# Attention steps with the projection's last part ahead of the weighted values, and weighted values released by half of the norm

### What does this kernel compute?

```python
def latent_attention(q, k_lat, v_lat, k_ctx, v_ctx):
    # q (B, S, H, d); keys = context keys ++ latent keys, one softmax
    k_all = jnp.concatenate([k_ctx, k_lat], axis=1)
    v_all = jnp.concatenate([v_ctx, v_lat], axis=1)
...
        s = jnp.einsum('bkgqd,bskd->bkgqs', q_blk, k_all).astype(jnp.float32) * scale
        p = jax.nn.softmax(s, axis=-1).astype(v_all.dtype)
        return jnp.einsum('bkgqs,bskd->bkgqd', p, v_all)
...
        attn = jax.nn.silu(ga) * latent_attention(q, k, v, kc, vc)   # (B, S, ATTN_WIDTH)
        conv = conv_branch(b, cg, hh, gc, conv_w[layer])
        y = jnp.concatenate([attn, conv], axis=-1) @ w_out[layer]
        x = x + gate[:, None, :] * y
...
    return rms_norm(x, final_norm_g)
```

### Which lines change?

The projection's code becomes a function `project` and is called ahead of the weighted values in two kinds of steps: where it holds the eighth and last part, and at p = 2 where it holds a part other than the first. The weighted values go bank by bank: both key chunks for quarters 0 and 1 (bank 4), then for quarters 2 and 3 (bank 5), in place of all four quarters per chunk. At p = 0 the first bank waits for half of the norm, the second for all of it. On VectorE the additions move ahead of `mix`, `fold` and `y_end` of the same step, and ahead of `norm` where the last part falls on p = 0. The 14 folds inside the steps move to other steps. The number and sizes of all operations stay.

```diff
--- before.py
+++ after.py
@@ -328,9 +328,7 @@
         xbuf = (0, 1, 0, 1, 2, 3, 0, 4)
         FIRST = 2
 
-        fold_at = {3: (1, 8), 8: (1, 12), 30: (2, 8), 36: (2, 12), 42: (3, 8), 48: (3, 12)}
-        for k in range(8):
-            fold_at[57 + 6 * k] = (k // 2, k % 2 * 4)
+        fold_at = {3: (1, 8), 6: (1, 12), 20: (2, 8), 23: (2, 12), 40: (3, 8), 44: (3, 12), 53: (0, 0), 56: (0, 4), 60: (1, 0), 63: (1, 4), 70: (2, 0), 73: (2, 4), 77: (3, 0), 80: (3, 4)}
 
 
         early_at, y_at = {}, {}
@@ -348,6 +346,14 @@
             for k, d in enumerate((2, 4, 5, 6)):
                 end_at.setdefault(8 * NP + 5 + blk * 32 + 31 + d, []).append((blk, k))
         late = sorted(i for i in end_at if i >= len(steps))
+
+        def part(i):
+
+            return early_at[i][-1][1] if i in early_at else y_at[i][2] if i in y_at else 0
+
+        def ahead(i):
+
+            return part(i) == 7 or part(i) > 0 and steps[i][1] == 2
 
         def gate_rows(j):
             return gate_bc[:, j * 256:j * 256 + 256]
@@ -598,15 +604,16 @@
             def pv(i):
                 it, p = steps[i]
                 g = iters[it][1] // 4
-                if p == 0:
-                    if it > 0:
-                        e.wait_ge(*vec_on("on", it - 1))
                 e.wait_ge(*act_exp(i))
-                for c in range(2):
-                    ch = 2 * p + c
-                    for q in range(4):
-                        r = e.matmul(o_bank(q // 2)[:, q % 2, :], PT[i % 4][:, c * 512 + q * 128:c * 512 + q * 128 + 128],
-                                     V[:, ch, g, :], start=ch == 0 and q % 2 == 0, stop=ch == NCHUNK - 1 and q % 2 == 1)
+                for j in range(2):
+                    if p == 0 and it > 0:
+                        e.wait_ge(*vec_on("on" if j else "half", it - 1))
+                    for c in range(2):
+                        ch = 2 * p + c
+                        for q in (2 * j, 2 * j + 1):
+                            r = e.matmul(o_bank(j)[:, q % 2, :], PT[i % 4][:, c * 512 + q * 128:c * 512 + q * 128 + 128],
+                                         V[:, ch, g, :], start=ch == 0 and q % 2 == 0,
+                                         stop=ch == NCHUNK - 1 and q % 2 == 1)
                 r.then_inc(pe_pv.up(i))
 
             def turn(it):
@@ -626,19 +633,7 @@
             e.wait_ge(*act_gc("silu", 7, 1))
             scores(0)
             e.wait_ge(*vec_cv("b", 7, 1))
-            for i in range(len(steps)):
-                it, p = steps[i]
-                if i + 1 < len(steps):
-                    scores(i + 1)
-                if p == 0 and it > 0:
-                    pv(i - 1)
-                elif p == 2:
-                    pv(i - 2)
-                    pv(i - 1)
-                elif p > 2:
-                    pv(i - 1)
-                if p == 4 and it > 0:
-                    turn(it - 1)
+            def project(i):
                 for n, j in early_at.get(i, ()):
                     c, blk = n // 4, 4 + n % 4
                     if n % 4 == 0 and j % 4 == 0:
@@ -663,6 +658,24 @@
                         r = y(blk, c, kc, 7, kc == 8, kc == 7)
                     if j == 7:
                         r.then_inc(pe_y.up(blk, c))
+
+            for i in range(len(steps)):
+                it, p = steps[i]
+                if i + 1 < len(steps):
+                    scores(i + 1)
+                if ahead(i):
+                    project(i)
+                if p == 0 and it > 0:
+                    pv(i - 1)
+                elif p == 2:
+                    pv(i - 2)
+                    pv(i - 1)
+                elif p > 2:
+                    pv(i - 1)
+                if p == 4 and it > 0:
+                    turn(it - 1)
+                if not ahead(i):
+                    project(i)
             pv(len(steps) - 1)
 
 
@@ -1232,7 +1245,8 @@
                 for q in range(4):
                     r = stt(on[it % 2][:, q, :], o_bank(q // 2)[:, q % 2, 0:128], rc[it % 2][:, q:q + 1],
                             bias_v[:, g, :], ALU.mult, ALU.add)
-                r.then_inc(vec_on.up("on", it))
+                    if q % 2:
+                        r.then_inc(vec_on.up("on" if q == 3 else "half", it))
 
             def mix(it):
                 t, h = iters[it]
@@ -1267,14 +1281,8 @@
             e.wait_ge(*vec_gate(7))
             for i in range(len(steps)):
                 it, p = steps[i]
-                if p == 0 and it > 0:
+                if p == 0 and it > 0 and part(i) < 7:
                     norm(it - 1)
-                if p == 4 and it > 0:
-                    mix(it - 1)
-                if i in fold_at:
-                    fold(*fold_at[i])
-                for blk, k in end_at.get(i, ()):
-                    y_end(blk, k)
                 for n, j in early_at.get(i, ()):
                     if j == 7:
                         e.wait_ge(*pe_early(n))
@@ -1291,6 +1299,14 @@
                         e.wait_ge(*vec_y("sq", *divmod(blk * 4 + c - 1, 4)))
                     stt(ytmp[:], x, 1.0, x, ALU.mult, ALU.mult, accum_out=ss4[blk % 2][:, c:c + 1]).then_inc(
                         vec_y.up("sq", blk, c))
+                if p == 0 and it > 0 and part(i) == 7:
+                    norm(it - 1)
+                if p == 4 and it > 0:
+                    mix(it - 1)
+                if i in fold_at:
+                    fold(*fold_at[i])
+                for blk, k in end_at.get(i, ()):
+                    y_end(blk, k)
             norm(15)
             for j in late:
                 for blk, k in end_at[j]:
```

### What did one profiled run look like?

One profiled execution on the slowest core, in us unless ns is written; L12 is line 12 of the kernel. 1 busy time (PEld: TensorE's weight loads), 2 busy tenths in 40 slices (PEclk: granted clock), 3 DMA queues, 4 the chain that ended last, 5 costly groups with the idle time before them and its releaser, 6 DMA issues.

```text
span 999.9 us, 18033 instructions; the slowest of 8 cores (996.0 to 999.9 us)
## 1 busy us (share of the span) xinstructions
PE 919.4 (92%) x7032; PEld 515.5 (52%) x7032; DVE 369.2 (37%) x619; ACT 476.2 (48%) x647; POOL 50.4 (5%) x66
## 2 busy tenths in 40 slices
PE   1267999999999999999999999999999999999996
PEld 1133454555654445444444545665666666666652
DVE  0111234436898793211222233234431113122236
ACT  1001226444767521010100015898999878778853
POOL 2020000000000000111110111000000000000000
PEclk9667999999999999999999999899999999999998
DMA  9999999993778539975556764832221702020125
GB/s 133 161 168 171 160 165 171 163 170 91 147 138 150 117 56 179 165 115 97 95 94 107 127 106 81 174 83 54 54 54 32 212 2 85 2 85 23 63 85 168
DMA packets 25729, 112.56 MB, mean 113 GB/s; under 512 B 1968, under 2 KB 10160, under 8 KB 17968
## 3 DMA queue, kind: packets, MB, share of 16 engines
q0 software_dynamic: 15456, 78.65, 48.9%
q1 hardware_dynamic: 10192, 32.78, 11.3%
HBM read 177.48 MB, written 12.58 MB: 190 GB/s over the span
## 4 chain that ended last, share of the span: by engine, by line
PE 76%; DMA 9%; DVE 6%; ACT 5%; issue 3%; POOL 0%; DVEq 0%; ACTq 0%; another core or an unknown queue 0%; POOLq 0%
PE PS L574 23%; PE PS L608 12%; PE PS L623 11%; PE PS L594 10%; PE PS L358 10%; DMA wm<-w_mod 9%; PE PS L386 5%; PE PS L410 3%; ACT PT L901 3%; PE PS L378 2%; DVE kraw L934 1%; DVE ssh L943 1%; ACT kraw L732 1%; DVE qraw L934 1%; DVE t2k L934 1%
## 5 line engine op out<-in xcount | busy, mean ns | idle before, releaser
L901 ACT ACTIVATE PT<-PS,smx 128x1024 bf16<-128x1024 f32 x272 | 298.8, 1114 | 55.1 <-PE PS L594 54.4
L574 PE MATMUL PS<-own,wcv 128*128 128x512 bf16 x1024 | 229.0, 378 | 0.0
L608 PEld LDWEIGHTS PS<-V,PT 128*128 128x128 bf16 x2176 | 144.2, 98 | 67.6 <-issue 12.8
L608 PE MATMUL PS<-V,PT 128*128 128x130 bf16 x2176 | 166.1, 220 | 3.6 <-ACT PT L901 1.6
L594 PE MATMUL PS<-qT,KT 128*128 128x512 bf16 x544 | 162.7, 381 | 2.4 <-ACT PT L901 2.0
L574 PEld LDWEIGHTS PS<-own,wcv 128*128 128x128 bf16 x1024 | 98.5, 97 | 117.4
L623 PE MATMUL PS<-wo,mixC 128*128 128x512 bf16 x256 | 87.1, 381 | 5.7 <-DVE xo L934 1.9
L410 PE MATMUL PS<-wkv,xa 128*128 128x512 bf16 x384 | 85.2, 379 | 0.0
L594 PEld LDWEIGHTS PS<-qT,KT 128*128 128x128 bf16 x544 | 51.8, 98 | 51.3 <-issue 8.3
L623 PE MATMUL PS<-wo,mixA 128*128 128x512 bf16 x256 | 66.0, 379 | 0.7 <-DVE mixA L934 0.7
L410 PEld LDWEIGHTS PS<-wkv,xa 128*128 128x128 bf16 x384 | 36.9, 98 | 42.0
(11 more groups left out here) (155 smaller groups left out, 885.8 us busy)
## 6 DMA issues: line engine op xcount, KB each, us to landing
wm<-w_mod POOLq DMA_DIRECT2D x16, 1024.0 KB, 29.5
wcv<-w_conv POOLq DMA_DIRECT2D x8, 2048.0 KB, 17.1
xa<-xT POOLq DMA_DIRECT2D x6, 2048.0 KB, 20.6
wgt<-w_gate POOLq DMA_DIRECT2D x8, 1024.0 KB, 20.3
wo<-w_out POOLq DMA_DIRECT2D x4, 2048.0 KB, 17.8
out<-xo SPq DMA_DIRECT2D x16, 512.0 KB, 3.6
own<-xq POOLq DMA_DIRECT2D x4, 1024.0 KB, 34.7
wq<-w_in POOLq DMA_DIRECT2D x4, 1024.0 KB, 36.8
```

What stands on the lines that cost most here:

```text
L574: r = e.matmul(b, w[:, kc, g, :], hT[tt][:, kc, :], start=kc == 0, stop=kc == KC - 1)
L608: r = e.matmul(o_bank(q // 2)[:, q % 2, :], PT[i % 4][:, c * 512 + q * 128:c * 512 + q * 128 + 128], V[:, ch, g, :], start=ch == 0 and q % ...
L901: e.activation(out=PT[i % 4][:], in_=bank2(i % 2 * 2), func=AF.Exp, scale=SM_SCALE, bias=smx[:, 2:3]).then_inc(act_exp.up(i))
```

### How fast was the old version?

| what | before |
| --- | --- |
| median of 3 runs, us | 1003.71 (1002.95 to 1064.15) |
| the profiled execution: time, span, us | 1001.44, 999.9 |
| TensorE matmul busy | 919.4 us, 92% |
| ScalarE busy, VectorE busy | 476.2 us (48%), 369.2 us (37%) |
| mean granted TensorE clock, all cores | 0.968 to 0.971 of full speed |
| exponential of a step (L901) | x272, mean 1114 ns |
| an ordinary step of TensorE | 1.10 us in iterations 0 to 7, 1.32 us in 8 to 15 |
| a whole iteration | 20.23 us (from 717.67 to 737.90 us), 23.47 us (from 799.75 to 823.22 us) |
| `fold` (L934, wo<-wo,gate_bc) | x16, mean 2398 ns |

### What was predicted before the run?

The prediction took TensorE to set the pace where the change acts, with its waits for VectorE left to gain: 5.5 + 2 + 3 = 10.5 us off 1003.7, about 993 us, range 986 to 1000.

### Did it help?

Run time went down by 1.2%.

The changed kernel takes 991.07 us (median; 1003.71 us before, 1003.22 us in the runs beside the experiments). The ratio is 0.9878, 95% interval 0.986 to 0.9896: 1.2%, about 12 us. The profiled execution took 991.04 us with a span of 989.3 us. TensorE is 93% busy (92% before) and the granted clock is 0.963 to 0.971 (0.968 to 0.971 before).

What follows compares the result with a forecast made beforehand.

Steps and rivals of the forecast that it cites:

- Hiding the addition behind another round of weighted values: At 32 projection ends, TensorE's wait for VectorE's bank 7 addition nearly goes: 0.22 us average, 7 us, of which 5.5 counted.
- The wait for the norm at an iteration's start: Weighted values lose 0.46 us behind the norm; seven such first-half places are covered: about 3 us, of which 2 counted.
- Two places where a projection ends on an iteration's first step: There the addition stands behind the norm, with waits of 1.7 and 1.5 us; adding first removes both: 3 us.
- The folds: VectorE's 16 folds of 2.4 us keep their total and land behind additions or norms with time to spare: nothing.
- The strongest way to the other side: Regrouped weighted values return to one accumulator after 260 columns, not 520: 0.05 us in 272 steps, 13.6 us, near 1007.

### Why was the prediction right in its main mechanism and wrong in two terms of its sum?

The main cause of the gain is that TensorE, the pacing engine of attention, no longer stands still for VectorE in two places: where a finished output projection gives bank 7 back, and where the norm at an iteration's start gives the output banks back. Putting a projection's eighth part ahead of the weighted values, with VectorE's additions first, took the kernel from 1003.2 to 996.2 us (ratio 0.9932). A projection part ahead at an iteration's third step and the release of the output banks half by half add the rest, to a ratio of 0.9878 and 991.07 us. Over the 14 iterations from the second norm to the last the kernel before needs 306.70 us, with the eighth part ahead alone 300.03 us, with everything 294.78 us: 6.67 and 5.25 us.

The prediction said 10.5 us off and 993 us; it was about 12 us and 991.07 us. The step that failed is its term for the norm: it counted the wait for the norm in the first eight iterations only and put the last eight at nothing without a reason, and they gave 2.5 us. A second step was wrong as well, that adding first removes the waits where a projection ends on an iteration's first step. By its terms, with the 11.9 us of the 14 iterations divided by the spacing of TensorE's scores from step to step:

- **Hiding the addition behind another round of weighted values, 5.5 us.** Right: 5.4 us. A place lost 0.28 or 0.29 us in the first half and mostly 0.22 or 0.29 us in the second, and nothing after. The reason given for taking less than 7 us was wrong. It was that ScalarE's pace would catch some of the first half, but there the step fell from 1.39 us all the way to 1.10 us. What was missing was places: 20 ordinary ones lost time in these iterations, and where the next wait was one for the norm the addition had cost little or nothing before.
- **The wait for the norm at an iteration's start, 2 us.** This is the term that was too small: 4.6 us. The first half gave 2.1 us, as counted. The second half, counted at nothing, gave 2.5 us: 1.8 us by the two edits at the iteration's start and 0.7 us by the eighth part ahead, which shortens three of these waits too. The list of TensorE's waits has next to none of them, as most of each wait falls under the drawn end of the matmul before. The chain of waits has it: in the kernel before, at an iteration's start of the second half,

```profile
798.68 0.43 PE PS L623 x2
799.11 0.43 PE PS L594 x2
799.55 0.20 issue
799.75 1.07 PE PS L608 x16
```

  TensorE had issued its scores by 799.55 us and stood 0.20 us until the norm was through, and in the changed kernel

```profile
838.70 0.43 PE PS L630 x2
839.13 0.43 PE PS L600 x2
839.56 0.91 PE PS L614 x16
```

  it does not. The 16 weighted values also run in 0.91 us in place of 1.07.
- **Two places where a projection ends on an iteration's first step, 3 us.** Too large: 1.9 us with the whole change, 0.6 us with the eighth part and the additions ahead alone. The prediction took the two waits of the list, 1.7 and 1.5 us, at face value. In the kernel before VectorE did the norm first and the addition second, and TensorE waited for the addition, which covered the wait for the norm. With the addition first, TensorE waits for the norm instead. At the first place (step 51) the two steps behind it went from 4.04 to 3.33 us, and to 2.79 us with the whole change. At the second (step 204), where VectorE also squares the row ahead of the norm, they went from 4.27 to 4.37 us, no gain at all, and to 3.61 us with the whole change. Moving only that square behind the norm took another 0.75 us off.
- **The folds, nothing.** Right from the second norm on: with their old steps the 14 iterations take 294.77 us. For the time before it stays open.
- **The strongest way to the other side, a cost of the new order of the weighted values.** It did not come: with the regrouping and the half release alone, eight of these matmuls still took 0.45 us and the kernel was faster (ratio 0.9971).

Two of the errors, one short by 2.6 us and one long by 1.1 us, partly offset each other in the sum, so that the forecast came nearer to 991 us than its terms deserve.

That the halves could be released one by one rests on their lying in different banks. The Trainium skill (PSUM — Partial Sum Buffer, section on PSUM bank collisions) tells authors to guard this memory by bank and not by address, since two engines on one bank at once raise an error while different banks run clean. The trace agrees as far as it goes: with the regrouping and half release alone TensorE started on bank 4 at 734.81 us, 0.20 us before VectorE's work on bank 5 ended, and neither took longer. Two engines on one bank were not tried here.

### What carries over to other kernels?

Where the pacing engine hands a single buffer to another engine, put work that does not need the buffer between its last use and its next, and make the consumer take that hand-over first; check what that pushes back on the consumer. Here the norm came to stand behind an addition, and at one place behind a square as well, which cost 0.75 us and was not needed. Release a two-buffer result when each half is done. The Trainium skill (Perfetto Trace Analysis, Optimizing Scalar/DVE Operations) advises, for engines that are not saturated but cause gaps elsewhere, to break up their instructions so that work completes sooner. This case is close to that: VectorE was 37% busy, its norm was four instructions already, and signalling after the second of them, with the weighted values regrouped to match, gave 3.85 us alone. Size the gain from the spacing of equal instructions in consecutive steps, and not from a list of waits, whose sum fell by only 4.9 of the 12 us here.

### What did the runs show of the hardware?

- Iterations of 19 to 25 us mostly repeat to 0.02 us across cores and runs as long as the granted clock is full. In the profiled execution of the changed kernel the clock did fall on four cores. The table by stretch for the slowest core, one of them (stretch, its length, then busy us and count for TensorE, its weight loads, VectorE, ScalarE and GpSimd, then granted clock, DMA share, GB/s):

```profile
770.00:790.00 20.00, 20.00 (x191) 13.13 (x189) 2.10 (x6) 16.92 (x16) 0.00 (x0) 0.97 0.84 249
790.00:815.00 25.00, 25.00 (x215) 15.79 (x213) 4.51 (x12) 18.95 (x18) 0.00 (x0) 0.91 0.01 2
815.00:838.00 23.00, 23.00 (x215) 14.83 (x212) 7.11 (x16) 19.55 (x20) 0.00 (x0) 1.00 0.28 92
```

  Cut into stretches of 2 us, the rows have a granted clock of 0.81 from 788 to 802 us. There two iterations took 21.81 and 24.72 us, on the cores of the other die 21.27 and 22.72 us: 2.5 us, more than some of the terms above. The kernel before lost up to 0.7 us in one iteration like this, on the four cores of one die (22.54 us against 21.88 us). TensorE had been busy without a gap before the clock fell, but it was so at full clock as well, and the cause stays open.
- Eight matmuls of 130 columns, each with its own weights, were issued in 0.45 us from start to start, 57 ns each (16 of them in 0.91 us). The Trainium skill (TensorE: Matmul & The Clock Gate, Back-to-back issue gap) gives about 81 ns for 128 columns in such a stream; the measurement is lower, and it decides here.
